# Value pages in two buffers instead of three, with one semaphore for each page slot, in a hybrid decoder step

**Profiler page.** One profiled execution on the slowest core, in us unless ns is written; L12 is line 12 of the kernel. 1 busy time (PEld: TensorE's weight loads), 2 busy tenths in 40 slices (PEclk: granted clock), 3 DMA queues, 4 the chain that ended last, 5 costly groups with the idle time before them and its releaser, 6 DMA issues.

```text
span 1638.8 us, 21644 instructions
## 1 busy us (share of the span) xinstructions
PE 1478.7 (90%) x8511; PEld 981.2 (60%) x8511; DVE 518.7 (32%) x1075; ACT 370.7 (23%) x854; POOL 203.6 (12%) x241
## 2 busy tenths in 40 slices
PE   7999999998989999994999989989999994989990
PEld 6888888865764333373788864448885673323330
DVE  1421334322372111142433234442513156111115
ACT  0111111132041111132100037660215023111113
POOL 0000000000003233222400000000000001344323
PEclk9999999999999999996999999999999996999995
DMA  8211323444466999856158787942525225999936
GB/s 299 76 52 59 125 103 112 169 182 174 166 278 233 395 389 385 342 205 242 60 182 317 275 303 294 342 170 105 204 78 230 103 104 217 359 371 381 353 129 169
DMA packets 84908, 357.73 MB, mean 218 GB/s; under 512 B 21833, under 2 KB 25449, under 8 KB 58177
## 3 DMA queue, kind: packets, MB, share of 16 engines
q1 hardware_dynamic: 50336, 271.23, 43.3%
q0 software_dynamic: 23584, 48.03, 8.6%
q10 hardware_dynamic: 10889, 37.10, 5.7%
HBM read 403.97 MB, written 33.11 MB: 267 GB/s over the span
## 4 chain that ended last, share of the span: by engine, by line
PE 79%; DVE 6%; ACT 5%; DMA 5%; issue 4%; POOL 1%; POOLq 0%; ACTq 0%; SPq 0%; DVEq 0%
PE PS L623 74%; DMA MKV<-in_moe_w_gu,OVR 3%; PE PS L1178 2%; DVE EX L1259 1%; DMA O<-in_moe_w_down,OVR 1%; PE PS L704 1%; DVE SM L1316 1%; PE PS L955 1%; ACT BIG L2122 1%; PE PS L1039 1%; ACT TOK L2064 1%; ACT BIG L2127 1%; ACT TOK L2070 1%; ACT X L1907 0%; PE PS L1200 0%
## 5 line engine op out<-in xcount | busy, mean ns | idle before, releaser
L623 PE MATMUL PS<-X,W 128*128 128x260 f32 x1264 | 292.5, 388 | 29.6 <-issue 16.4
L623 PEld LDWEIGHTS PS<-X,W 128*128 128x128 f32 x1264 | 241.5, 193 | 70.6 <-issue 29.2
L623 PE MATMUL PS<-O,W 128*128 128x260 f32 x1024 | 230.6, 386 | 2.4 <-DVE O L1636 1.6
L623 PEld LDWEIGHTS PS<-O,W 128*128 128x128 f32 x1024 | 195.0, 191 | 37.6 <-issue 3.4
L1845 ACT ACTIVATE BIG<-PS 128x512 f32<-128x512 f32 (+2 forms) x161 | 75.1, 466 | 320.3 <-PE PS L623 226.2
L623 PE MATMUL PS<-W,BIG 128*64 128x512 f32 x512 | 117.6, 613 | 2.0 <-DVE BIG L1764 2.0
L2339 POOL TENSOR_TENSOR SM<-SM,O 128x5 f32<-128x5 f32 x2 | 0.4, 196 | 824.7 <-DVE SM L1714 824.7
L1769 DVE SCALAR_TENSOR_TENSOR BIG<-BIG,SM,PS 128x256 f32<-128x256 f32 x32 | 15.4, 480 | 247.6 <-ACT BIG L2196 247.6
L623 PE MATMUL PS<-MKV,BIG 128*64 128x512 f32 (+1 forms) x384 | 90.9, 523 | 1.0 <-ACT BIG L1845 1.0
L623 PEld LDWEIGHTS PS<-W,BIG 128*64 128x64 f32 x512 | 36.8, 141 | 71.8 <-issue 71.8
L1252 DVE SCALAR_TENSOR_TENSOR X<-X,PS 128x260 f32<-128x260 f32 x64 | 27.1, 423 | 154.4 <-PE PS L623 154.4
(11 more groups left out here) (326 smaller groups left out, 1844.9 us busy)
## 6 DMA issues: line engine op xcount, KB each, us to landing
W<-in_moe_w_gu SPq DMA_DIRECT2D x64, 1024.0 KB, 10.5
TMP<-in_moe_w_down SPq DMA_DIRECT2D x32, 1024.0 KB, 9.9
W<-in_fox_kt SPq DMA_DIRECT2D x64, 512.0 KB, 5.5
W<-in_fox_v SPq DMA_DIRECT2D x64, 512.0 KB, 6.2
W<-in_mem_kt SPq DMA_DIRECT2D x16, 1024.0 KB, 9.5
W<-in_cache_mem_v SPq DMA_DIRECT2D x16, 1024.0 KB, 8.5
y_rows<-BIG ACTq DMA_DIRECT2D x32, 512.0 KB, 8.9
W<-in_mem_wkv SPq DMA_DIRECT2D x13, 1024.0 KB, 4.9
```

The lines of the kernel that those rows point to most:

```text
L623: return nc.tensor.matmul(out, lhsT, rhs, start=start, stop=stop, **kw)
```

**Old kernel.**

- time, median of 3 runs: 1642.75 us (1640.83 to 1645.77)
- time of the profiled execution: 1640.83 us
- its span: 1638.8 us
- TensorE busy: 1478.7 us, 90% of the span
- VectorE, ScalarE, GpSimd busy: 32%, 23%, 12%
- TensorE on the chain that ended last: 79%
- DMA on that chain: 5%

**Reference program.**

```python
def fox_sample(q, k, v, logf, k_past, v_past, logf_past):
    ...
    lp = jnp.einsum('bqhd,bkhd->bhqk', q, k_past)
    ...
    p = jax.nn.softmax(logits, axis=-1).astype(v.dtype)
    o = jnp.einsum('bhqk,bkhd->bqhd', p[..., :P], v_past) + jnp.einsum('bhqk,bkhd->bqhd', p[..., P:], v)
    return o.reshape(B, T, H * Dh)
...
k_past = cache_fox_k[o, page_table].reshape(bs, -1, FOX_HEADS, FOX_HEAD_DIM)
v_past = cache_fox_v[o, page_table].reshape(bs, -1, FOX_HEADS, FOX_HEAD_DIM)
mix_p = fox_prompt(qp, kp, vp, lfp) @ fox_w_o[o]
mix_s = fox_sample(qs, kss, vss, lfs, k_past, v_past, lf_past) @ fox_w_o[o]
```

**Patch.** The value pages use two buffers of four pages (slots 4 to 7) instead of three, so a quad's fetch waits for the product of the quad two before it, not three before it. The first two blocks of the output projection `fox_o`, which go to slots 0 and 1, are issued between the key quads 12 to 15 instead of after the value quads. The semaphores of the quads and of the memory tiles (`quad0` to `quad2`, `samples`) are replaced by one for each page slot (`page0` to `page7`), and TensorE waits for four of them in place of one.

```diff
--- before.py
+++ after.py
@@ -370,21 +370,16 @@
         PTM = view(TMPF, 512, 2, 2, P)
         HEADS_M = view(TMPF, D, D)
 
-        def keys_in(i):
-
-            return S(f"quad{i % 2}"), 64 * (i // 2 + 1)
-
-        def values_in(i):
-
-            return S(f"quad{i % 3}"), 64 * (i // 3 + 1 + (PAGES if i % 3 < 2 else 0))
-
-        def sample_in(l, n):
-
-            return S("samples"), 64 * (4 * l + n + 1)
-
-        def page(quad, j):
-            slot = (4, 6, 0)[quad] + j // 2
-            return W[:, slot, j % 2 * D:(j % 2 + 1) * D]
+        def page_in(k, n):
+
+            return S(f"page{k}"), 16 * (n + (4 if k % 2 == 0 else 0))
+
+        def sample_in(l, j, n):
+
+            return S(f"page{2 * j}"), 16 * (n + (4 + 2 * PAGES) * l)
+
+        def page(n):
+            return W[:, 4 + n // 2, n % 2 * D:(n % 2 + 1) * D]
 
         def sample(j):
             return W[:, 4 + j, :]
@@ -501,36 +496,35 @@
                 s_, _ = arrived(n)
                 sp.dma_start(W[:, PROJ.slot[n], :], w_src[name][n - PROJ.block0[name]]).then_inc(s_, 16)
 
-            def fox_quad(cache, i, quad):
+            def fox_quad(cache, i):
 
                 s_, c = divmod(i, PAGES)
                 for j in range(4):
                     n = (4 * s_ + j) * PAGES + c
                     e = sp.value_load(PT[0:1, n:n + 1], min_val=0, max_val=cache.shape[0] - 1)
-                    sp.dma_start(page(quad, j), cache[bass.ds(e, 1)].rearrange("n p d -> p (n d)")).then_inc(S(f"quad{quad}"), 16)
+                    k = i % 2 * 4 + j
+                    sp.dma_start(page(k), cache[bass.ds(e, 1)].rearrange("n p d -> p (n d)")).then_inc(S(f"page{k}"), 16)
 
             def key_quad(i):
                 if i >= 2:
                     sp.wait_ge(S("qk"), i - 1)
-                fox_quad(a["fox_kt"], i, i % 2)
+                fox_quad(a["fox_kt"], i)
 
             def value_quad(i):
-                if i >= 3:
-                    sp.wait_ge(S("pv"), i - 2)
-                elif i == 2:
-                    sp.wait_ge(S("proj_acc"), max(PROJ.released(n) for n in range(FOX_IN, FOX_IN + 12) if PROJ.slot[n] < 2))
+                if i >= 2:
+                    sp.wait_ge(S("pv"), i - 1)
                 else:
                     sp.wait_ge(S("qk"), 15 + i)
-                fox_quad(a["fox_v"], i, i % 3)
+                fox_quad(a["fox_v"], i)
 
             def memory_keys(l, s_):
                 for j in range(4):
-                    sp.dma_start(sample(j), a["mem_kt"][l, 4 * s_ + j]).then_inc(S("samples"), 16)
+                    sp.dma_start(sample(j), a["mem_kt"][l, 4 * s_ + j]).then_inc(S(f"page{2 * j}"), 16)
 
             def memory_values(l, s_):
                 for j in range(4):
                     dst = sample(j).rearrange("p (c n) -> p c n", c=2)
-                    sp.dma_start(dst, a["cache_mem_v"][l, 4 * s_ + j].rearrange("(c p) n -> p c n", p=P)).then_inc(S("samples"), 16)
+                    sp.dma_start(dst, a["cache_mem_v"][l, 4 * s_ + j].rearrange("(c p) n -> p c n", p=P)).then_inc(S(f"page{2 * j}"), 16)
 
             def fixed_gu(l, r):
 
@@ -575,14 +569,14 @@
                         key_quad(3 + 2 * i)
                         key_quad(4 + 2 * i)
                     key_quad(11)
-                    for i in range(12, 2 * PAGES):
-                        key_quad(i)
+                    for i in range(2):
+                        load(PROJ.block0["fox_o"] + i)
+                        key_quad(12 + 2 * i)
+                        key_quad(13 + 2 * i)
                     for i in range(2 * PAGES):
                         value_quad(i)
-                    sp.wait_ge(S("pv"), 2 * PAGES - 1)
-                    for i in range(4):
-                        if i == 2:
-                            sp.wait_ge(S("fa_o"), 8)
+                    sp.wait_ge(S("fa_o"), 8)
+                    for i in range(2, 4):
                         load(PROJ.block0["fox_o"] + i)
                     sp.wait_ge(S("st_key"), 16)
                     sp.wait_ge(S("st_mkv"), 48)
@@ -899,11 +893,12 @@
                             pe.wait_ge(S("qblk"), 1)
                         if i == PAGES:
                             pe.wait_ge(S("logf_out"), 1)
-                        pe.wait_ge(*keys_in(i))
+                        for j in range(4):
+                            pe.wait_ge(*page_in(i % 2 * 4 + j, i // 2 + 1))
                         for f in range(KT):
                             for j in range(4):
                                 last = mm(bank(4 + 2 * s_ + c // 4)[32 * j:32 * j + 16, c % 4 * P:(c % 4 + 1) * P],
-                                          QBLK[:, 4 * s_ + j, f * 16:(f + 1) * 16], page(i % 2, j)[:, f * P:(f + 1) * P], f == 0, f == KT - 1)
+                                          QBLK[:, 4 * s_ + j, f * 16:(f + 1) * 16], page(i % 2 * 4 + j)[:, f * P:(f + 1) * P], f == 0, f == KT - 1)
                         last.then_inc(S("qk"), 1)
 
                     def new_logits():
@@ -981,11 +976,12 @@
                             pe.wait_ge(S("s_turned"), 5)
                         if i == PAGES:
                             pe.wait_ge(S("sa_out"), 3)
-                        pe.wait_ge(*values_in(i))
+                        for j in range(4):
+                            pe.wait_ge(*page_in(i % 2 * 4 + j, PAGES + i // 2 + 1))
                         for g in range(2):
                             for j in range(4):
                                 last = mm(bank(2 + g)[32 * j:32 * j + 16, :], PTX[:, s_, c, 32 * j:32 * j + 16],
-                                          page(i % 3, j)[:, g * 512:(g + 1) * 512], c == 0, c == PAGES - 1)
+                                          page(i % 2 * 4 + j)[:, g * 512:(g + 1) * 512], c == 0, c == PAGES - 1)
                         last.then_inc(S("pv"), 1)
 
                     def collect(s_):
@@ -1051,7 +1047,8 @@
                 def sample_keys(s_):
                     if s_ == 0:
                         pe.wait_ge(S("qm"), l + 1)
-                    pe.wait_ge(*sample_in(l, s_))
+                    for j in range(4):
+                        pe.wait_ge(*sample_in(l, j, s_ + 1))
                     for c in range(KT):
                         for j in range(4):
                             last = mm(bank(2)[32 * j:32 * j + 4, s_ * NMEM:(s_ + 1) * NMEM], QM[:, 4 * s_ + j, c * 4:(c + 1) * 4],
@@ -1069,7 +1066,8 @@
                     pe.wait_ge(S("s_turned"), 5 * l + 1)
                     if s_ == 1:
                         pe.wait_ge(S("sa_out"), 4 * l + 1)
-                    pe.wait_ge(*sample_in(l, 2 + s_))
+                    for j in range(4):
+                        pe.wait_ge(*sample_in(l, j, 2 + s_ + 1))
                     for c in range(2):
                         for g in range(2):
                             for j in range(4):
```

**Forecast.** TensorE was taken to set the pace in layer 1's forgetting attention. Stops of 13.6 us, less 1 or 2 us of softmax waits, plus 1 to 2 us of clock, entered as 1642.75 + 12.5 = about 1655 us, range 1647 to 1666.

**Effect.** The edit cost 1.4% of the run time.

| | before | after |
|---|---|---|
| time, median | 1644.26 us | 1667.15 us |
| ratio, 95% interval | | 1.0135, 1.0103 to 1.0167 |
| profiled execution, span | 1638.8 us | 1662.4 us |
| TensorE busy | 1478.7 us | 1491.2 us |
| instructions | 21644 | 21715 |

A forecast was written before the change was run, and what follows sets the result against it.

The forecast's parts named there:

- the stops: Layer 1's forgetting attention, value groups 2, 5, 10 and 13: TensorE stands about 3.4 us at each, 13.6 us.
- the clock behind the stops: TensorE's products after each stop: low clock adds up to about 2 us more per stop, counted as 1 to 2 us in all.
- the page-by-page waits: TensorE's waits for single pages: bring nothing, as all four pages of a group are waited for together.
- The longer gaps of 9.65 us: Value groups with a step without a value group between: the gap is nearly enough for a fetch of 9.9 us.
- The other way that the prediction weighed: Value pages land in about 3.6 us with two groups queued, short gaps nearly suffice, about 1645 us; same 10%.
- The absorbed softmax waits: TensorE in the attention: the stops absorb one or two microseconds of softmax waits, taken off the 13.6 us.
- The weight blocks and the key pages: Off the path: two output-weight blocks come earlier, the last two still wait; key pages keep two buffers, gaps of some 14 us suffice.

**Why the prediction was right about the stops and too low on the whole.**

The prediction was 1655 us (1647 to 1666), slower with a chance of 86%; the kernel took 1667.15 us against 1644.26, 22.9 us more where 12.5 were forecast. The direction and the main cause were right; the time lies above the range, and the size fell short by nearly half. The step that failed most is the term for the clock behind the stops; a term put at nothing, the page-by-page waits, comes second.

**The main cause: two buffers instead of three.** With two, the fetch of a group of four pages starts only when the products of the group two before it end, and it takes 9.4 us (3.3 us between the first and the fourth issue on SyncE, 5.3 us for the last page to land, and 0.8 us before the first issue). Where the attention's schedule leaves only 6.6 us, TensorE stands: four stops of 2.90, 3.37, 2.73 and 3.22 us and one of 0.46, 12.7 us in all, where there were none. With the two buffers kept and the semaphores as before, the kernel was still slower by 1.43% (1.18 to 1.68%) and waited 13.1 us for pages; with three buffers and the new semaphores, it waited for none and was slower by 0.33% (0.11 to 0.56%). With two buffers but the value groups spread evenly over the steps, the waits for pages fell to 3.9 us and the median to 1659.29 us: most of the waiting comes from the short gaps. The Trainium skill, Perfetto Trace Analysis, section Optimization Strategy, says that the same gap repeating on the engine that should be saturated can mean too few buffers; the trace agrees, four alike stops of 2.7 to 3.4 us in the changed kernel and none with the third buffer.

**The stops: right.** The prediction reckoned with a fetch of 9.9 us against a gap of 6.57 us, four times 3.4 = 13.6 us; the trace shows 9.4 us and 12.7 us. The longer gaps of 9.65 us, called nearly enough, sufficed. The wait of 0.46 us stood where the gap was 14.6 us: its last page took 10.3 us to land, and GpSimd had issued four transfers of 128 KB right behind it. The other way that the prediction weighed, pages that land in 3.6 us because only two groups are in the queue, did not come about: the first page of such a group landed in 3.5 us, the fourth in 5.3 us, against 5.5 us before.

**The clock behind the stops: mis-sized, the larger miss.** The prediction saw that sixteen products had taken 4.54 us instead of 2.38 behind a stop of 2.62 us (two more stops, of 0.33 and 0.69 us, lay between), allowed "up to about 2 us more per stop", and then counted 1 to 2 us in all. Each of the four stops was followed by a stretch at low clock: sixteen products took 3.24, 3.60, 2.85 and 3.02 us instead of 1.91, and with the few behind them that is 6.6 us, 1.6 us a stop. The granted clock was 1.00 up to the stop and 0.66 over the 5 us behind it. The row at hand gave the right size for one stop; there was no ground to expect it at only one of four. With the output-weight blocks late again, and with one semaphore per buffer again, the four stops of 2.9 to 3.5 us each cost 1.5 to 1.7 us at low clock behind them too: twelve stops of twelve in three kernels. Where the four stops were filled with five products that nobody reads, behind a stop of only 1.30 us, the clock stayed full at three places, with 4.56 us for the filling and 1.91 us for the value products: there the low clock went with the long stop. Where they were filled with two, the filling took 1.98 us at one place and 3.5 to 3.7 us at the other three, with the value products back at 1.91 or 2.01 us: the price was then paid by the filling, and the median stayed at 1668.48 us. No run removed the low clock everywhere, so its sum rests on the timeline. Nor is every low clock owed to a stop: in the kernel before, the ninth value group took 3.27 us with no wait right before it, and 1.91 us in the changed kernel. Over the value groups the clock therefore cost 5.3 us more than before, not 6.6. The Trainium skill, TensorE: Matmul & The Clock Gate, Part 1, describes TensorE's clock as throttled by default, with activity releasing it. By that rule every stop that lets the clock fall is paid for in the work behind it; the trace agrees, with the 1.6 us at each of the four stops.

**"Pages waited for one by one bring nothing": wrong by about 3 us.** It brought a loss. The added waits make TensorE's program longer (the whole kernel went from 21644 to 21715 instructions), and a stop in the issue of its instructions, 0.68 us before and behind nine full products, came to lie among eight tiny products that follow 128 short ones. It took 2.14 us there, and the sixteen products behind it ran partly at low clock, 5.46 us instead of 4.04 (granted clock from 919 to 930 us 0.84, before 1.00). From the short products to the first transposes the kernel needed 49.26 us instead of 46.19. All six kernels with the added waits that were run needed 48.1 to 50.5 us there; the kernel before and the changed kernel with its old semaphores needed 46.2 and 46.5. With the semaphores as the only change, the kernel took 1651.18 us against 1645.43, ratio 1.0033 (1.0011 to 1.0056), 3.7 us of it in this stretch. Why the stop moved and grew, whether it follows the position in the instruction stream, was not tried; it is only argued. Left open, too, is why the changed kernel with its old semaphores, at 1666.13 us, was not measurably faster than with the new ones (1667.15 us); the intervals of the two ratios are about 0.3% to either side, some 5 us, and can hide 3.

**The absorbed softmax waits: wrong.** The prediction took one or two microseconds off because the stops would absorb waits for ScalarE. TensorE's waits of 0.33 us for the softmax came ahead of the stops and stayed, at three of the four; only the one in front of the third was gone, which shortened the way there by 0.5 us. At the end of the attention two waits for ScalarE were 1.4 us shorter in all, but TensorE's products there ran at low clock, and the end took 1.3 us longer.

**The sum itself: too low by its own terms.** 13.6 us of stops, less one or two for the softmax waits, plus 1 to 2 for the clock, make 12.6 to 14.6 us, not the 12.5 that was added to 1642.75. With 13.6 us it would have said about 1656 us, still far below 1667.15.

**The weight blocks and the key pages: right.** With the blocks issued late again the kernel took 1669.47 us, with page waits of 13.6 us and a stop of 2.03 us in the same place among the tiny products; no wait for a key page appeared in any of the traces.

Summed as the trace gives it: 12.68 us of stops, 6.56 us of low clock behind them, 3.07 us from the short products to the transposes and 0.80 us of rest (in which 1.3 us at the ninth value group are gained and 1.3 us at the end of the attention are lost) are 23.11 us, the shift of the output projection's start from 1108.65 to 1131.76 us.

**What to carry to other kernels.**

When a buffer is taken away, compare the time from release to last landing, with the issues of all parts of a group, with the shortest gap in the consumer's schedule, not the mean one: here groups of four pages started 5.7 us apart on average, so that the mean gap from the end of one to the start of the second behind it was 2 x 5.7 - 1.9 = 9.5 us, enough for a fetch of 9.4 us, and the loss came from four gaps of 6.6 us. Leave room above that: with all gaps at 10 us or more two waits were left, of 1.05 and 2.81 us, where the last page took 6.6 and 9.7 us to land and not 5.3. Price a stop of TensorE with the slow stretch behind it: half as much again in this kernel (6.6 us on 12.7), and price it at every stop once a row shows it at one. Waits added to a saturated engine's program need not be free even where they hold nothing up: here the kernel with them alone was slower by 0.11 to 0.56%.

**What was not expected of the hardware.**

- Behind four stops of 1.30 to 1.37 us the clock was low three times (the two products there took 3.5 to 3.7 us, not 1.98), behind four of 1.30 us in the kernel with five products once (6.26 us, not 4.56); behind twelve stops of 2.7 to 3.5 us it was low twelve times. A wait of 1.05 us for a page, with the value groups spread evenly, was followed by products at full clock (1.91 us).
- The clock was also low where no stop stood right ahead: 3.27 us for sixteen products in the kernel before (granted clock 0.62 over 4 us), some 2 us behind sixteen products of four columns.
- A page of 512 KB that landed in 5.3 us took 10.3 us where GpSimd issued four transfers of 128 KB at the same time, and 9.7 us in a second kernel where it did; whether these are the cause was not tried.
- With some seventy more instructions a stop moved and grew in TensorE's issue: 0.68 and 0.96 us behind nine full products without the added waits, 1.1 to 2.2 us in the middle of eight tiny ones with them, and the products behind it ran at low clock.
